# Loading each page of a compressed K/V cache in one transfer instead of two

## The edit

The K and the V half of a page come in one transfer of 512 KB with rows of 2 x 2 KB, instead of two transfers of 256 KB. Four transfers make a round instead of eight. They share one semaphore, so that both sums wait for all four, and all four wait until both sums of the round before are done. The buffer, the bytes and the sums stay as they are.

```diff
             def page_units(i, c):
 
                 pages = [page_at(nc.sync, "cache_cmp_kv", 32 * i + 8 * s4 + c) for s4 in range(4)]
-                for kv in range(2):
-                    wait(sp, sem("pages_used"), 16 * i + 2 * c + kv + 1)
-                    for s4 in range(4):
-                        nc.sync.dma_start(PGT[:, kv, s4], pages[s4][:, kv * 512:(kv + 1) * 512]).then_inc(
-                            sem(f"pages_landed{kv}"), 16)
+                wait(sp, sem("pages_used"), 16 * i + 2 * c + 2)
+                for s4 in range(4):
+                    nc.sync.dma_start(PGT[:, :, s4], pages[s4].rearrange("t (k c) -> t k c", k=2)).then_inc(
+                        sem("pages_landed"), 16)
 
             def page_sums(i, c, kv):
 
-                wait(pe, sem(f"pages_landed{kv}"), 64 * (8 * i + c) + 64)
+                wait(pe, sem("pages_landed"), 64 * (8 * i + c) + 64)
                 if c == 0:
                     wait(pe, sem(f"means_staged{kv}"), i + 1)
```

## What the kernel has to compute

```python
def even_layer(x, ...):
    h = rmsnorm(x, norm_g)
    u, v, z_a, p, z_b = split_cols(h @ w_in, EVEN_SPLITS)      # (520, 2048) @ (2048, 5120)
    ...

def past(pool):                                                # pool: (160, 128, 2, 4, 128) f32
    return pool[page_table].reshape(db, past_len, 2, C_KV_HEADS, HEAD_DIM)

full_cmp = jnp.concatenate([past(pool_cmp), kv_cmp], axis=1)
means = blocks(kv_cmp).astype(jnp.float32).mean(axis=2)        # 64-token blocks, K and V
```

## The kernel as it stood

| | before |
|---|---|
| time, median of 3 runs | 2244.68 us (2240.42 to 2246.82) |
| the profiled execution, its time and its span | 2244.09 us, 2242.5 us |
| TensorE busy, share of the span | 2131.4 us, 95% |
| VectorE, ScalarE, GpSimd busy | 824.8, 738.9, 403.1 us |
| chain that ended last | PE 88%, DVE 5%, DMA 3%, issue 3% |
| page sums (line 802) in that chain | 3% |
| page transfers | 256, of 256.0 KB, median 3.7 us from issue to landing |
| bytes moved | 370.00 MB, mean 165 GB/s |

### Its profile

How to read it: one execution, slowest core, us unless ns; L and a number is a source line. 1 busy time by engine, 2 the same in 40 slices (tenths; PEclk the granted TensorE clock), 3 DMA queues, 4 the chain that set the end, 5 groups by cost and what they waited for, 6 DMA issues and landing times.

```text
span 2242.5 us, 47774 instructions
## 1 busy us (share of the span) xinstructions
PE 2131.4 (95%) x17752; PEld 1890.0 (84%) x17752; DVE 824.8 (37%) x1227; ACT 738.9 (33%) x1208; POOL 403.1 (18%) x570
## 2 busy tenths in 40 slices
PE   3799999999999997999999999999999989998999
PEld 3588888898889996999999999987777755557999
DVE  3524133242253335322232332433333356665221
ACT  3322112222132223222222333456545345554221
POOL 2010100101000000542343555011221210000000
PEclk7899999999999996999999999999999999999999
DMA  7575765657724453555543335688887621103442
GB/s 240 174 216 153 229 200 175 206 163 229 225 77 142 141 178 95 162 161 162 179 130 102 105 98 177 192 278 273 283 300 270 217 92 48 48 25 108 124 141 80
DMA packets 374985, 370.00 MB, mean 165 GB/s; under 512 B 17793, under 2 KB 289354, under 8 KB 374034
## 3 DMA queue, kind: packets, MB, share of 16 engines
q1 hardware_dynamic: 338562, 287.25, 42.3%
q0 software_dynamic: 20640, 63.51, 8.4%
q10 hardware_dynamic: 15616, 16.98, 2.2%
HBM read 335.67 MB, written 49.21 MB: 172 GB/s over the span
## 4 chain that ended last, share of the span: by engine, by line
PE 88%; DVE 5%; DMA 3%; issue 3%; SPq 1%; ACT 1%; POOLq 0%; POOL 0%; ACTq 0%; DVEq 0%
PE main L363 58%; PE main L912 7%; PE aux L1120 3%; PE acc L802 3%; PE aux L993 3%; PE main L1163 2%; PE aux L1006 2%; DMA v_ring<-cache_sel_kv 2%; PE acc L1188 2%; PE acc L1055 1%; PE aux L852 1%; PE acc L1037 1%; DVE act_lo L664 1%; DVE a_max L1971 1%; PE main L1172 1%
## 5 line engine op out<-in xcount | busy, mean ns | idle before, releaser
L363 PE MATMUL main<-act_hi,w_hi 128*128 128x260 f32 x3616 | 1047.0, 290 | 45.6 <-DVE act_lo L664 16.7
L363 PE MATMUL main<-act_lo,w_hi 128*128 128x260 f32 x3616 | 1027.4, 284 | 0.0
L363 PE MATMUL main<-act_hi,w_lo 128*128 128x260 f32 x3616 | 1026.9, 284 | 0.0
L363 PEld LDWEIGHTS main<-act_hi,w_hi 128*128 128x128 f32 x3616 | 686.6, 190 | 114.8 <-issue 78.4
L363 PEld LDWEIGHTS main<-act_lo,w_hi 128*128 128x128 f32 x3616 | 688.0, 190 | 0.1
L363 PEld LDWEIGHTS main<-act_hi,w_lo 128*128 128x128 f32 x3616 | 687.8, 190 | 0.0
L350 DVE TENSOR_TENSOR w_lo<-w_raw,w_hi 128x2048 fp32r<-128x2048 f32 x129 | 297.9, 2309 | 297.6 <-ACT w_hi L345 291.7
L345 ACT CAST w_hi<-w_raw 128x2048 fp32r<-128x2048 f32 x129 | 245.7, 1905 | 60.7 <-issue 24.8
L912 PE MATMUL main<-act_hi,w_hi 128*128 128x260 f32 x512 | 162.7, 318 | 0.0
L912 PE MATMUL main<-act_hi,w_lo 128*128 128x260 f32 x512 | 145.5, 284 | 0.0
L912 PE MATMUL main<-act_lo,w_hi 128*128 128x260 f32 x512 | 145.2, 284 | 0.0
(11 more groups left out here) (276 smaller groups left out, 2050.4 us busy)
## 6 DMA issues: line engine op xcount, KB each, us to landing
cmp_pages<-cache_cmp_kv SPq DMA_DIRECT2D x256, 256.0 KB, 3.7
w_raw<-w_in_odd SPq DMA_DIRECT2D x56, 1024.0 KB, 5.5
w_raw<-w_in_even SPq DMA_DIRECT2D x40, 1024.0 KB, 5.7
k_ring<-cache_sel_kv SPq DMA_DIRECT2D x128, 256.0 KB, 4.1
v_ring<-cache_sel_kv POOLq DMA_DIRECT2D x128, 256.0 KB, 5.0
w_raw<-w_out_even SPq DMA_DIRECT2D x16, 1024.0 KB, 6.8
w_raw<-w_out_odd SPq DMA_DIRECT2D x16, 1024.0 KB, 6.9
win_kv_sample_out<-state_win_kv SPq DMA_DIRECT2D x8, 2044.0 KB, 10.2
```

The lines of the kernel that those rows point to most:

```text
L363: ins = nc.tensor.matmul(MP[:, b, 0:HALF], w_[:, slot, k, :], x_[:, k, b * HALF:(b + 1) * HALF], start=(k == 0 and q == 0), stop=(k == KT ...
```

## Timing with the edit

Slower: a run takes 6.3% more time than it did.

| | before | after |
|---|---|---|
| time, median | 2245.75 us (4 runs, 2240.42 to 2249.16) | 2385.26 us (4 runs, 2375.23 to 2394.95) |
| ratio | | 1.0627, 95% interval 1.0589 to 1.0665 |
| span of the profiled execution | 2242.5 us | 2376.1 us |

A forecast was written before the change was run, and what follows sets the result against it. The prediction took TensorE to bound the projection stage, with page loading off the path. Waits of 28 x 2.4 = 67 us, with nothing later taking them back, gave 2311 us, range 2283 to 2336.

The forecast's parts named there:

- the mechanism of the wait: Projection stage, even layer: all 2 MB wait for the V sums, and the next K sums wait for all of it.
- TensorE bounds the stage: Projection stage of the even layer, 70 to 626 us: TensorE busy 543.6 of 556 us, so faster page loading gives almost nothing.
- The late release and the joint landing together are the loss: Page buffer: before, K transfers waited only for K sums; now 2 MB wait for V sums, costing 67 us.
- The gap is 6.3 us on average, and 28 rounds wait: V sums' end to next K sums: 5.85 us, up to 1.05 more; waits in 7 of 8 rounds, 4 passes.
- 2.10 MB land in 8.4 to 9.2 us: Page loads between sums: 6.8 to 7.6 us for bytes at 309 and 277 GB/s, about 1.6 us start and finish.
- the wait term: TensorE ahead of the next K sums: about 2.4 us of waiting in each of 28 rounds, 67 us.
- The waits are the whole loss: Projection stage: the only loss counted was 28 x 2.4 = 67 us of TensorE waiting.
- The rival, that larger transfers land in time: Page loads: larger transfers with half the issues land within 5.85 us, giving 2244 us; chance of same time 0.08.

## Afterwards

### Why the prediction was wrong

The direction was right, and so was the mechanism of the wait: 2311 us were forecast, with at most 2336, and 2385.26 us were measured. Two steps failed: the landing time was sized too low, and the clock behind the waits had no term at all. The loss was forecast at 67 us and is 139.5 us. The main cause of the outcome is a closed loop on one buffer. A round sums the K halves of its four pages first and their V halves later (K sums and V sums). After the change no byte of the next round may start before the V sums of the present round are done, and the next K sums need every byte; in the 28 rounds that follow another one within a pass, the time between the two went from 6.46 to 9.87 us, and TensorE waits out the difference, 95 us. Another 37 us come from the lower clock behind most of these waits.

- *TensorE bounds the stage, so nothing can be gained there by loading.* Held. Loading each page in one transfer but releasing it as early as before took 2246.64 us against 2246.22 for the kernel before.
- *The late release and the joint landing together are the loss, not the size of the transfers.* Held. With 256 KB transfers, late release and joint landing together the kernel took 2398.42 us; with the late release alone 2265.0 us, with the joint landing alone 2272.67 us. Each alone puts only 1 MB into the gap between V sums and next K sums.
- *The gap is 6.3 us on average, and 28 rounds wait.* Held nearly: 6.46 us in the trace before, and 30 waits after. Moving the K sums in the changed kernel, and with them the gap, moved the time: 2.9 us less of it gave 2481.56 us, and 12.1 us instead of 6.46 gave 2235.41 us.
- *2.10 MB land in 8.4 to 9.2 us.* This step failed by its size: the landing took 9.87 us. The rate was not too high (277 to 309 GB/s assumed; 320 GB/s by halving the bytes, with the K sums moved ahead so that the landing is seen bare), but the part beside the bytes was taken as 1.6 us from the quickest single transfer of 256 KB in the trace, and it is 2.9 us by the same halving. The Trainium skill, "DMA: Bandwidth & Descriptors", section "Anatomy of one DMA", gives about 2.0 us of fixed cost for one transfer on another issuing path. The 2.9 us here are those of a whole round and are larger; no run here shows that figure for itself. With 9.87 us the wait term would have been 28 x (9.87 - 6.46) = 95 us instead of 67, and the sum 2340 us, still 45 us short. The last part of the landing stays open: where the K sums come earlier, the same 2.10 MB took 9.45 us, and what adds the other 0.42 us is not known. The weights that share the DMA engines with the pages are not enough: the rounds without them took 9.63 us after the change and 9.16 us with the earlier K sums.
- *The waits are the whole loss; TensorE's work between them takes as long as before.* The prediction has no term for this and gives no reason, and this step failed. After 2.8 us of idling (336.6 to 339.4 us in one round) the clock was granted at 0.50, the level of 1.2 GHz, for the next 3 us, and K sums to V sums took 8.15 us instead of 7.00 on average: 32 x 1.15 = 37 us. With 24 matmuls per round, whose results nobody reads, in the place of the waiting the clock of the stage rose from 0.92 to 0.98, K sums to V sums fell to 7.04 us, and the time fell to 2340.01 us, 45 us less, with 9.77 us still from V sums to K sums. The Trainium skill, "TensorE: Matmul & The Clock Gate", Part 1, says that the clock is gated between 1.2 and 2.4 GHz by how busy the engine has been; the trace agrees, with 1.00 ahead of that wait and 0.50 behind it. It did not fall behind every wait: in 9 of those 28 rounds K sums to V sums took 6.92 to 6.94 us, as before.

Wait and clock, 95 and 37 us, make 132 us; the profiled spans differ by 133.6 us, and the medians by 139.5 us. The rival, that larger transfers land in time, needed 360 GB/s and no start. The landing as a whole had 320 GB/s and 2.9 us beside the bytes.

### What to carry to other kernels

When two transfers are merged into one, their release and their landing are merged too: ask for each buffer how long the time from its last reader to its next reader is, and whether all of the merged bytes fit into it, start and finish included. TensorE, which waited 3.3 us on average here, paid a second time, at a lower clock behind most of the waits (37 us beside 95), so a wait of TensorE is to be priced with what runs after it. Shorter waits cost little more than themselves: with the late release alone 20 waits of 1.0 us on average left K sums to V sums at 7.09 us, against 7.00. Where a single buffer must stay, moving its readers together (both sums after step 27 of a weight tile's 32) opens the gap at no cost: the kernel before became 0.7% faster by it (0.9934, 0.9913 to 0.9955), and the changed one 0.4% faster than the kernel before (0.9958, 0.9945 to 0.9971).

### What had not been expected of the hardware

Making the K and V sums in one break between two steps of a weight tile, instead of in two breaks, saves time even where nothing waited. In the kernel before, a round without work between its tiles takes 6.94 + 1.06 + 5.85 = 13.85 us from K sums to K sums; with the sums joined it takes 13.52 us. Over 32 rounds that is 10.6 us; measured were 13.3 us with the small transfers and 9.3 us with the large ones. The joined sums in the timeline of the kernel before with both sums after step 27:

```profile
302.34 1.92 PE L802 MATMUL acc<-cmp_pages,page_blocks 128*32 128x512 f32 x16
```

Sixteen matmul records take 1.92 us in one piece, where two pieces of eight took 1.06 us each.

Matmuls whose results nobody reads can be worth their place: 24 of them per round, about 2.9 us, gave back 45 us. They ran in time that was lost anyway, and the granted clock of the stage was 0.98 with them and 0.92 without.
